# SSM rows regrouped as (token % 8, channel % 16), one group per 128x128 tile

## The edit

A partition of the SSM's rows becomes (token % 8, channel % 16), so that a 128x128 tile holds one group and a whole chunk. `u_rows` issues 16 transfers per block instead of 4, eight each from the sync queue and from ScalarE's. `st1` has two column tiles of 64 side by side, `st2` one full matmul and row tiles of 64. The zero padding of `BP` and `WC` goes, and with it `out_a` on ScalarE; `inside` makes one block row per group, which `k_out` lays into `s_k` by 32 transfers per layer. `W1` is no longer sent through DRAM. The result of `st2` stands in rows (`GR`) and returns to channels (`G_`) by 64 transfers per layer, 32 from each of the two queues; GLU and the convolution's evictions of blocks 2 and 3 wait for them. The order of `st2` and `pool` changes.

```diff
         for pt in range(4):
-            yield [("in_mats", l, pt, 0), ("in_mats", l, pt, 1)]
-            yield [("in_mats", l, pt, 2), ("in_mats", l, pt, 3)]
+            yield [("in_mats", l, pt, 0), ("in_mats", l, pt, 1)]
...
-            yield rest + [("inside", l, pt, 0), ("inside", l, pt, 1)]
+        yield [("inside", l, 0), ("inside", l, 1)]
+        yield [("k_out", l)]
...
         put("ln_sum", l, 1)
+        put("st2", l, 2)
         put("edge", l)
         put("pool", l, 0)
+        put("st2", l, 3)
+        put("g_rows", l)
+        put("ln_stat", l, 0)
         put("pool", l, 1)
-        put("ln_stat", l, 0)
-        put("pool", l, 2)
         put("ln_stat", l, 1)
         put("ln_rs", l, 0)
         put("ln_rs", l, 1)
+        put("pool", l, 2)
         put("ln_apply", l, 0)
-        put("st2", l, 2)
         put("pool", l, 3)
-        put("st2", l, 3)
         put("ln_apply", l, 1)
...
+    def g_row(f, gg):
+        of = GR[16 * f:16 * f + 16].rearrange("p (m g) c -> p m g c", g=8)[:, :, gg]
+        return G_[16 * gg:16 * gg + 16, :, f], of
+    def u_row(b, gg, h):
+        f = 4 * h + b
+        to = UD[16 * f:16 * f + 16].rearrange("p (m g) c -> p m g c", g=8)[:, :, gg]
+        return to, STG[b][16 * gg:16 * gg + 16, :, 256 * h:256 * h + 256]
...
     # sync queue; ScalarE has the same with f in range(4, 8) and u_row(b, gg, 0)
+        def g_rows(l):
+            for pt in range(4):
+                e.wait_ge(A.sem, A.at("st2", l, pt, 3))
+            for f in range(4):
+                for gg in range(8):
+                    to, of = g_row(f, gg)
+                    e.dma_start(out=to, in_=of).then_inc(t.sem, t.tick(l))
+        def k_out(l):
+            for s in range(8):
+                for j in range(4):
+                    e.dma_start(out=s_k[16 * s:16 * s + 16, :, j, 16 * s:128],
+                                in_=KS[32 * j:32 * j + 16, :, 0:128 - 16 * s]).then_inc(t.sem, t.tick(l))
...
     # TensorE, st1
-                    for h in range(2):
-                        t = e.matmul(ps[:, q4, ri * 256:ri * 256 + 256], lhsT=W1[:, q, h, ri], rhs=UD[:, q, h],
-                                     start=h == 0, stop=h == 1)
+                    for g in range(2):
+                        t = e.matmul(ps[64 * g:64 * g + 64, q4, ri * 256:ri * 256 + 256], lhsT=W1[:, q, ri, 64 * g:64 * g + 64],
+                                     rhs=UD[:, 2 * q + g], start=True, stop=True, tile_position=(0, 64 * g))
     # TensorE, st2
-                            t = e.matmul(ps[32 * g:32 * g + 32, k + b, o + d:o + 256], lhsT=a, rhs=r,
-                                         start=n == 0, stop=n == len(steps) - 1, tile_position=(0, 32 * g))
+                for g in range(2):
+                    e.matmul(out[g], lhsT=KM[:, q // 2, 2 * (q % 2) + g], rhs=UD[:, 2 * q + g], start=True, stop=False)
+                for ri in range(2):
+                    for g in range(2):
+                        r = slice(64 * g, 64 * g + 64)
+                        t = e.matmul(out[g][:, 1:256], lhsT=WC[r, q, ri, 1:9].rearrange("p a b -> p (a b)"),
+                                     rhs=HPREV[r, q, ri, 0:255], start=False, stop=ri == 1, tile_position=(64 * g, 0))
     # TensorE, glu
-                    e.wait_ge(A.sem, A.at("st2", l, 3, b))
+                    for name in ("g_sp", "g_act"):
+                        e.wait_ge(ds(name).sem, ds(name).at(l))
     # ScalarE, conv
+            if m == 0:
+                if b == 0:
+                    e.wait_ge(ds("k_out").sem, ds("k_out").at(l))
+                for name in ("g_sp", "g_act"):
+                    if b > 1:
+                        e.wait_ge(ds(name).sem, ds(name).at(l))
```

More of the change, by code:

```diff
@@ L116, in prep @@
             yield [("in_mats", l, pt, 0), ("in_mats", l, pt, 1)]
-            yield [("in_mats", l, pt, 2), ("in_mats", l, pt, 3)]
[L118 to L124, removed]
+            if l and pt < 3:
+                yield [("powers", l, pt + 1, 0)]
+                yield [("powers", l, pt + 1, 1)]
+                yield []
         for pt in range(4):
             for ri in range(2):
[L127 to L135, removed]
-            yield rest + [("inside", l, pt, 0), ("inside", l, pt, 1)]
[L137 to L141, removed]
+                yield [("out_v", l, pt, ri)]
+        yield [("inside", l, 0), ("inside", l, 1)]
+        yield [("k_out", l)]
         if l:
-            for k, whats in enumerate(turns(l, 0, 8)):
-                yield (rest if k == 0 else []) + whats
+            yield from turns(l, 0, 8)
     def block(what, l, b):
@@ L223, in course @@
     put("x_first")
+    put("k_zero")
     for l in range(NL):
@@ L308, in course @@
             put("hc_pad", l)
-            put("w1_in", l, 0)
             drain(blocks("u", l, (1, 2, 3)))
-            for pt in range(1, 4):
-                put("w1_in", l, pt)
+            drain(block("p", l, 0))
             sc = ssm(l)
-            drain(blocks("p", l, (0, 1)))
+            drain(block("p", l, 1))
             for whats in blocks("c", l, range(NB)):
@@ L562, in build_once @@
     STG = [at("stg%d" % i, [4, 512], BF16, o_x + o) for i, o in enumerate((0, 4096, 32768, 36864, 8192, 12288, 40960))]
-    SQ = {k: at("sq_" + k, [8, 512], BF16, o) for k, o in (("rb", o_rb), ("s", o_rc))}
-    RS = {"rb": [at("rs_rb%d" % i, [512], F32, o_rb + 8192 + 2048 * i) for i in range(2)],
-          "s": [at("rs_s%d" % i, [512], F32, o) for i, o in enumerate((o_rc + 16384, o_x + 14336))]}
+    SQ = at("sq", [8, 512], BF16, o_rb)
+    RS = [at("rs%d" % i, [512], F32, o_rb + 8192 + 2048 * i) for i in range(2)]
     SGF = [at("sgf%d" % i, [512], F32, o_rb + 12288 + 2048 * i) for i in range(2)]
@@ L580, in build_once @@
            [at("ph1_%d" % i, [2, 2, 256], F32, o_re + o) for i, o in enumerate((2304, 6400, 10496))]]
[L581 to L587, removed]
+    FBT = at("fbt", [16, 3, 16], BF16, o_re + 2304)
+    BPS = [[at("bp%d_%d" % (l, i), [2, 4, 8, 16], BF16, o_rb + o + 2048 * i) for i in range(2)] for l, o in enumerate((12288, 0))]
+    KS = at("ks", [8, 128], BF16, o_rb + 4096)
+    KD = at("kd", [8, 16], F32, o_rb + 6144)
+    MASK = COLS[:, C_MASK:C_MASK + 16].unsqueeze(1).to_broadcast([128, 8, 16])
     ps = nc.alloc_psum_tensor("ps", [128, 8, 512], F32)
@@ L633, in prev_stat @@
             return n, seq[k - 1]
-        return None if n < 2 else (n - 1, (0, 1, 2, 3)[-1] if (n - 1) % 2 == 0 else ORD[-1])
+        return None if n < 1 else (n - 1, (0, 1, 2, 3)[-1] if (n - 1) % 2 == 0 else ORD[-1])
     def prev_rs(n, b):
         seq = [(nn, bb) for nn in range(n + 1) for bb in ((0, 1, 2, 3) if nn % 2 == 0 else ORD)
-               if bb % 2 == b % 2 and norm_place(nn)[0] == norm_place(n)[0]]
+               if bb % 2 == b % 2]
         k = seq.index((n, b))
@@ L657, in stage, with u_landed @@
         return 2 + b % 2, ("u", 2 + b) if b < 2 else ("c", b - 2)
+    def u_landed(e, l, b):
+        for name in "uv":
+            e.wait_ge(ds("%s%d_%d" % (name, l, b)).sem, ds("%s%d_%d" % (name, l, b)).at())
+    def g_row(f, gg):
[5 more added lines that the diff above has]
+        return to, STG[b][16 * gg:16 * gg + 16, :, 256 * h:256 * h + 256]
     def wrap_out(l, hq):
@@ L698, in u_rows @@
         def u_rows(l, b):
-            if l:
-                return
             t = ds("u%d_%d" % (l, b))
             e.wait_ge(A.sem, A.at("u", l, b, 3))
-            for gg in range(4):
-                to = UD[32 * b:32 * b + 32].rearrange("p (m g) a c -> p m g (a c)", g=4)[:, :, gg]
-                e.dma_start(out=to, in_=STG[b][32 * gg:32 * gg + 32]).then_inc(t.sem, t.tick())
+            for gg in range(8):
+                to, of = u_row(b, gg, 1)
+                e.dma_start(out=to, in_=of).then_inc(t.sem, t.tick())
         def uc_rows(l, b):
@@ new lines, in k_out @@
+        def k_out(l):
+            t = ds("k_out")
+            if l:
+                for h in range(2):
+                    e.wait_ge(ds("km%d" % h).sem, ds("km%d" % h).at(0))
+            else:
+                e.wait_ge(ds("k_zero").sem, ds("k_zero").at())
+            e.wait_ge(A.sem, A.at("k1", l, 1))
+            e.wait_ge(V.sem, V.at("k0", l, 1))
+            for s in range(8):
+                for j in range(4):
+                    e.dma_start(out=s_k[16 * s:16 * s + 16, :, j, 16 * s:128],
+                                in_=KS[32 * j:32 * j + 16, :, 0:128 - 16 * s]).then_inc(t.sem, t.tick(l))
@@ L806, in fold_scale @@
+        def g_rows(l):
+            t = ds("g_sp")
+            for pt in range(4):
+                e.wait_ge(A.sem, A.at("st2", l, pt, 3))
+            for f in range(4):
+                for gg in range(8):
+                    to, of = g_row(f, gg)
+                    e.dma_start(out=to, in_=of).then_inc(t.sem, t.tick(l))
         def fold_scale(l):
@@ L846, in begin @@
             e.dma_start(out=IDENT[:, :], in_=d_ident[:, :]).then_inc(ds("ident").sem, ds("ident").tick())
[L848 to L855, removed]
```

(178 more changed lines are left out.)

118 lines of the change are left out of this document (32 added, 86 removed).

## The program it belongs to

```python
h = rms_norm(x, norm1); z = h @ w_in
u_a, v_b, u_c = z[..., :512], z[..., 512:1536], z[..., 1536:2048]
# s5_mixer, per group: h_t = abar * h_{t-1} + bbar u_t;  y = Re(C h) + D u
bu = einsum('bsgp,gnp->bsgn', u, bbar)                # complex
h = associative_scan(combine, (abar, bu))             # over 2048 tokens
y = Re(einsum('bsgn,gpn->bsgp', h, c)) + d_skip * u
g = gelu(y); y_a = (g * sigmoid(g @ w_glu + b_glu)) @ ssm_w_proj
x = x + merge(y_a, conv(v_b), pool(u_c)) @ w_out
x = x + (silu(h2 @ w_gate) * (h2 @ w_up)) @ w_down    # h2 = rms_norm(x)
```

## Where the time went without the edit

| | |
|---|---|
| median of 3 runs | 2070.3 us |
| the profiled execution, its own time | 2069.5 us |
| its span on the slowest core | 2068.0 us |
| TensorE busy (matmul) | 1978.3 us, 96% |
| VectorE busy | 1009.8 us, 49% |
| ScalarE busy | 674.6 us, 33% |
| chain that ended last | TensorE 92%, VectorE 4%, ScalarE 2%, issue 2% |

### Its profile

One profiled execution on the slowest core, in us unless ns is written; L12 is line 12 of the kernel. 1 busy time (PEld: TensorE's weight loads), 2 busy tenths in 40 slices (PEclk: granted clock), 3 DMA queues, 4 the chain that ended last, 5 costly groups with the idle time before them and its releaser, 6 DMA issues.

```text
span 2068.0 us, 31211 instructions; the slowest of 8 cores (2064.4 to 2068.0 us)
## 1 busy us (share of the span) xinstructions
PE 1978.3 (96%) x11536; PEld 916.2 (44%) x11536; DVE 1009.8 (49%) x1480; ACT 674.6 (33%) x1122; POOL 87.2 (4%) x164
## 2 busy tenths in 40 slices
PE   3799899999999999999999989999999999999996
PEld 1344544444444444444444454444444444444443
DVE  6789664444454444433353885444446223233235
ACT  6633672222343203115242258322224110101123
POOL 1001000000000000000000000000000000000000
PEclk9999999999999999999999999999999999999999
DMA  9538242112523213133368644312252220413103
GB/s 229 129 69 137 55 103 41 31 32 41 143 51 52 62 21 70 28 67 92 92 192 169 135 89 81 82 22 41 40 144 41 41 41 1 72 31 51 32 11 163
DMA packets 57235, 156.32 MB, mean 76 GB/s; under 512 B 6016, under 2 KB 26880, under 8 KB 54528
## 3 DMA queue, kind: packets, MB, share of 16 engines
q0 software_dynamic: 22032, 79.14, 23.3%
q1 hardware_dynamic: 32176, 72.03, 11.4%
q10 hardware_dynamic: 2880, 3.15, 0.6%
HBM read 193.58 MB, written 25.17 MB: 106 GB/s over the span
## 4 chain that ended last, share of the span: by engine, by line
PE 92%; DVE 4%; ACT 2%; issue 2%; DVEq 0%; ACTq 0%
PE ps L925 85%; PE ps L1091 3%; PE ps L1042 1%; DVE gt L1471 1%; PE ps L1071 1%; PE ps L1014 1%; ACT sq_s L1312 1%; DVE h L1474 1%; DVE bp L1471 0%; PE ps L975 0%; DVE idx L1478 0%; ACT po L1378 0%; DVE x L1474 0%; PE ps L1106 0%; DVE csq L1471 0%
## 5 line engine op out<-in xcount | busy, mean ns | idle before, releaser
L925 PE MATMUL ps<-h,slot 128*128 128x512 bf16 x5376 | 1201.5, 380 | 7.4 <-DVE h L1474 6.4
L925 PEld LDWEIGHTS ps<-h,slot 128*128 128x128 bf16 x5376 | 524.1, 98 | 641.1 <-issue 14.6
L1471 DVE TENSOR_TENSOR actb<-ps,sgf 128x512 bf16<-128x512 f32 x176 | 121.5, 691 | 413.3 <-PE ps L925 400.0
L925 PE MATMUL ps<-actb,slot 128*128 128x512 bf16 x1408 | 305.8, 379 | 0.0
L1453 ACT ACTIVATE sgf<-ps 128x512 f32<-128x512 f32 x176 | 105.0, 597 | 590.2 <-PE ps L925 572.2
L1474 DVE SCALAR_TENSOR_TENSOR acc<-gt,ps 128x512 f32<-128x512 f32 x180 | 123.4, 687 | 238.9 <-PE ps L925 237.6
L1446 ACT ACTIVATE gt<-ps,hb 128x512 f32<-128x512 f32 x192 | 130.7, 686 | 330.2 <-PE ps L925 330.1
L925 PEld LDWEIGHTS ps<-actb,slot 128*128 128x128 bf16 x1408 | 137.4, 98 | 166.1 <-issue 0.2
L1471 DVE TENSOR_TENSOR x<-ps,x 128x512 f32<-128x512 f32 x192 | 130.3, 689 | 135.0 <-PE ps L925 135.0
L868 POOL DMA_DIRECT2D slot<-wts x144 | 76.0, 530 | 1774.1 <-PE ps L925 1549.2
L925 PE MATMUL ps<-mg,slot 128*128 128x512 bf16 x512 | 113.4, 383 | 5.1 <-DVE mg L1474 5.1
(11 more groups left out here) (148 smaller groups left out, 1232.2 us busy)
## 6 DMA issues: line engine op xcount, KB each, us to landing
slot<-wts POOLq DMA_DIRECT2D x150, 512.0 KB, 7.3
x<-xT SPq DMA_DIRECT2D x16, 512.0 KB, 18.4
x<-xT SPq DMA_DIRECT2D x4, 2048.0 KB, 18.9
x_mid<-x SPq DMA_DIRECT2D x4, 2048.0 KB, 9.0
x<-x_mid SPq DMA_DIRECT2D x4, 2048.0 KB, 16.6
outT<-x SPq DMA_DIRECT2D x4, 2048.0 KB, 6.5
uc<-stg SPq DMA_DIRECT2D x64, 64.0 KB, 7.6
hc<-stg SPq DMA_DIRECT2D x32, 128.0 KB, 2.8
```

Of the source, the lines that this page charges most:

```text
L925: ins = e.matmul(out, lhsT=a, rhs=b, start=k == 0, stop=k == len(pairs) - 1)
L1471: return e.tensor_tensor(out=out, in0=a, in1=b, op=op)
```

## Timing with the edit

Run time went up by 2.5%.

The changed kernel takes 2124.8 us (median of 4 runs, 2110.3 to 2126.7) against 2069.8 us: 1.025 times the time before, interval 1.0205 to 1.0296. In three of its four runs two neighbouring cores (in one of them four) end later than the others, the last of them by 12 to 17 us, with a granted TensorE clock near 0.965 where most have 0.973; in the run of 2110.3 us none does, so about 15 us of the median belong to that. Runs in which a whole die had a lower clock and the time was over 1.5% longer are left out of every median and ratio here.

A forecast was written before the change was run, and what follows sets the result against it. TensorE was taken to bound the kernel. 26 us added and 7 + 5 + 7 = 19 us removed, with shorter `st2` already taken off the added stages, made it about 7 us slower: 2077 us, range 2054 to 2098.

The forecast's parts named there:

- ScalarE issues 32 transfers for 22 us ahead of the pool's evictions: Way back of g, each layer: ScalarE's issues take about 22 us directly before evictions of pool and ln_stat; TensorE stands.
- 10 and 13 us net: The two layers' pool stages, of 45 and 46 us, grow by 10 and 13 us, shorter `st2` already taken off.
- fill the eight banks: At the pool, TensorE can fill eight banks while ScalarE issues its transfers, and only then stands; no separate size.
- A tile of `st2`: Matmuls from states to outputs: 48 wider ones replace 112, about 1.7 us instead of 3.24, 6 us saved per layer.
- 7 of the 8 us: First layer, 86 to 126 us: less preparation on VectorE and ScalarE wins back 7 us of TensorE's 8 us idle.
- The strongest way to the other side: ScalarE's issues overlap TensorE's scan waits; stage grows only 3 us per layer, ending at 2060 us; chance of faster 0.33.
- FFN and the second layer's blocks: Some 5 of 7 us won from matrix-building gaps in the FFN; 3 us lost to ScalarE's issues in `u` blocks.
- `st1`'s forecast 7 us: Matmuls into the states: pairs of 64 columns side by side halve 1.75 us per 16, saving 7 us over eight.

## Afterwards

### Why the prediction had the direction right and the size wrong

Forecast were 2077 us within 2054 to 2098; measured were 2124.8 us. The main cause of the slowdown is the way back of the SSM's output to channel order, 64 transfers per layer, half of them issued by ScalarE ahead of evictions that TensorE waits for. With all of them left out the kernel took 2071.0 us, the same as before (ratio 1.0001); with only ScalarE's 32 left out it took 2086.4. On a core without the extra clock loss ScalarE's half cost 21.4 us and the rest of the way back 18.4 (2107.5, then 2086.1, then 2067.7 us); the means over all cores, without the late pairs, give 25 and 15. The split belongs to this order of leaving out, since both queues issue at the same time. The median fell further, by 38.5 and 15.4, because the late pairs of cores were gone too.

- *ScalarE issues 32 transfers for 22 us ahead of the pool's evictions, and TensorE stands.* The mechanism was right, and the issues' time to the number: they took 21.3 us, 0.66 each. The mis-sized term is what that does to the stage, forecast as 10 and 13 us net and measured as 17.7 and 19.6 on an undisturbed core. I let TensorE "fill the eight banks" first. In fact the statistics and one pool tile used them up in 4 us, and it stood for 20.8 of the 21.3. The net had 6 us of shorter `st2` taken off already, of which 2.6 came, so 3.4 us of the miss in each stage are the next point's. The sync queue's half had no price at all: it was issued at the same time (32 in 20.9 us), and without ScalarE's issues TensorE still waited 7.0 us before GLU for those rows to land.
- *A tile of `st2`, the matmuls from states to outputs, falls from 3.24 to 1.7 us, 6 us per layer.* The step that failed is that changing between full matmuls and row tiles of 64 was given no price. The row tiles did run in pairs, 0.12 us from one pair to the next, and 24 matmuls at such steps would need about the 1.7 us. But at each change from full to row tiles or back 0.20 us passed from start to start instead of 0.12, and a tile has eight changes: some 0.7 of the 0.9 us that were missing. A tile took 2.6 us and the four saved about 2.6 per layer. The wait is as long where the next matmul writes another bank, so it goes with the change of form and not with adding to the same bank; what it would be with the full matmuls kept together was not tried. The Trainium skill, TensorEngine Tiling (Array Packing), Key Properties, says that different tiles can execute in parallel; the trace agrees for these row tiles (two begun within 0.03 us), and for the column tiles of `st1` (16 in 1.00 us from start to start instead of 1.75).
- *In the first layer the lighter preparation of matrices wins 7 of the 8 us that TensorE stands idle between 86 and 126 us.* This step failed twice, and the first convolution began 6.6 us later on core 6, 4 as a mean over the undisturbed cores. First, the sum left out that ScalarE issues there too. It charged 3 us for the `u` blocks of the second layer and nothing for the first, where eight issues of 5.4 to 7.1 us stand ahead of the squares of the next block and hold TensorE for 7.1 and 6.3 us on core 6 (6.6 to 8.1 and 0.2 to 4.6 on the other undisturbed cores); with these transfers issued by the sync queue alone the first convolution began 5.8 us earlier than before. Second, the idle time was not won: in the stretch named it grew from 8.0 to 14.6 us, of which 11.8 are one wait for VectorE's preparation, now held together in one step, and that wait stayed when the sync queue issued everything. What was earlier then came from fewer and shorter matmuls (132.7 us busy up to there against 139.7), not from less waiting (26.6 us idle against 25.4). Whether the preparation in smaller steps would take the 11.8 us away was not tried.
- *The slowest core is like the others.* Never said, but the sum rests on it. In three of four runs a pair of neighbouring cores lost some 15 us more, and the metric is the slowest core. The cause of that stays open.
- *The strongest way to the other side, issues overlapping with waits for the scan.* It didn't happen: the last scan was done and its GELU evicted before the first issue.
- *FFN and the second layer's blocks, 5 us won and 3 lost.* About right as a sum: from the merge to the second layer's convolution the change won 3.7 us on core 6, with 2.5 us of waits for ScalarE's evictions in the `u` blocks.

By stretch, on core 6 and as the difference of the means over the undisturbed cores, with `st1`'s forecast 7 us put where they stand (3.5, 2.6 and 0.9):

| stretch | forecast us | core 6 us | mean us |
|---|---|---|---|
| start to first convolution | -10.5 | +6.6 | +4.1 |
| to the merge | +10 | +17.7 | +18.8 |
| to the second layer's convolution | -4.6 | -3.7 | -2.5 |
| to the last fold | +12.1 | +19.6 | +19.2 |
| rest | 0 | -0.6 | +0.1 |
| sum | +7 | +39.6 | +39.7 |

About half of the miss is the start, the other half the two stages; the rest of the way to the median, some 15 us, is the late pair of cores.

### What to carry to other kernels

Here a DMA held its issuing engine's queue for about 0.7 us, with 32 KB as with 128 KB: count issues times the issue time of a row, and look what stands behind them in that engine's queue, above all evictions that give TensorE its banks back. A layout that saves TensorE a few us per layer must not need dozens of small transfers on an engine that evicts; here 64 of 32 KB per layer cost 39.8 us on an undisturbed core, both layers together. Count the changes between forms of matmul as well as the matmuls: here each cost 0.08 us more than the 0.12 us of a step. When one cost is found in one layer, look for the same instruction in every stage that runs it.

### What the hardware showed that was not expected

A transfer of 32 KB held ScalarE's queue for 0.66 us (32 in 21.27 us) and the sync queue for about the same time (32 in 20.89), about as long as one of 128 KB did before (0.70: four in 2.81 us), while landing took a median of 2.0 us. The Trainium skill, DMA: Bandwidth & Descriptors, Issuing engines are not separate DMA queues, says that starting DMAs from several engines saves only the time to initiate them, "which is usually small relative to the DMA itself". Here it was a third of the time to landing, and it was what the kernel waited for.

A change between full matmuls and row tiles of 64 had a price of its own: 0.20 us from start to start, both ways, where steps within one form took 0.12 us. From the last column tile of `st1` to the next full matmul it was 0.20 us too.

The clock of neighbouring cores can stay low while TensorE works without a gap. Windows of the changed kernel, core 0, then core 6:

```profile
125.00:200.00 75.00, 75.00 (x321) 31.91 (x320) 54.25 (x68) 19.30 (x35) 2.11 (x4) 0.81 0.42 72
```

```profile
125.00:200.00 75.00, 75.00 (x413) 34.44 (x415) 66.59 (x81) 24.87 (x46) 3.90 (x8) 1.00 0.52 94
```

Both cores had stood about 10 us before (9.9 and 11.8 us for VectorE's chain) and then were busy throughout. Core 6 was granted the upper level (2.4 GHz), core 0 throughout 0.81, between the levels of 1.2 and 2.4 GHz, and did 321 matmuls instead of 413. It began the first convolution 12.6 us later. Such pairs came in three of four runs of the changed kernel and in one of four with the `u` transfers all on the sync queue. In the 19 runs without ScalarE's transfers on the way back (4 without these alone, 15 without any) none came. As the low stretch lies ahead of those transfers, it isn't shown that they cause it.
